# Another order of the setup loads and a token-major first gate weight in a four-layer hybrid kernel

### What does this kernel compute?

```python
# block 1, twice: three branches and an output product
h = rms_norm(x, norm_g); proj = h @ w_in              # 1024 x 8704
...
x = x + merged @ w_out
# x = rms_norm(x, final_norm_g), then block 2, twice:
x = x + 0.5 * swiglu(rmsnorm(x, ffn1_norm[l]), ffn1_w_gu[l], ffn1_w_down[l])
x = x + hybrid_mixer(rmsnorm(x, mix_norm[l]), ...)
x = x + 0.5 * swiglu(rmsnorm(x, ffn2_norm[l]), ffn2_w_gu[l], ffn2_w_down[l])

def swiglu(h, w_gu, w_down):                          # w_gu: 1024 x 5632
    gate, up = jnp.split(h @ w_gu, 2, axis=-1)
    return (jax.nn.silu(gate) * up) @ w_down
```

### What was edited?

At the start, the broadcast rows of parameters and the two constant tables move behind the first four weight pieces in the sync engine's queue (the broadcasts were issued by ScalarE's), and both first weights are split ahead of the second row tile of x. At each feed-forward entry the first weight's products are made by row tile, tokens on the partitions: row tile 0 (`g0h`, `g0l`) before the second row tile is normed, row tile 1 in the weight's own step; the result is gated in that form and transposed back (`gt`) after the second weight. Seven of the 18 unread products go. The placement of the second block's pieces in the ring is searched in another way.

```diff
-        out += [("xt", m, 1, 0), q(3, 1)] + xe(3) + [("sq", m, 3), ("nl", m, 0, 0), ("rs", m, 1),
-                ("xt", m, 1, 1), ("nl", m, 0, 1), ("kb", m, 0), ("rn", m, 1), ("kb", m, 1), ("xm", m, 1, 0), ("xm", m, 1, 1), ("sh", second),
-                ("nl", m, 1, 0), ("nl", m, 1, 1), ("sl", second)]
+        out += [("xt", m, 1, 0), q(3, 1)] + xe(3) + [("sq", m, 3), ("nl", m, 0, 0), ("nl", m, 0, 1),
+                ("sh", second), ("g0h", first[1]), ("rs", m, 1), ("xt", m, 1, 1), ("g0l", first[1]), ("rn", m, 1), ("kb", first[1]), ("xm", m, 1, 0), ("xm", m, 1, 1), ("nl", m, 1, 0), ("nl", m, 1, 1), ("sl", second)]
...
         out.append(("gu", f, j))
+        if j == 1:
+            out.append(("gt", f))
...
 FIRST = [("sq", 0, 0), ("sq", 0, 1), ("xt", 0, 0, 0), ("xt", 0, 0, 1), ("rs", 0, 0), ("sq", 0, 2), ("xt", 0, 1, 0),
-         ("sq", 0, 3), ("rs", 0, 1), ("xt", 0, 1, 1), ("rn", 0, 0), ("xm", 0, 0, 0), ("xm", 0, 0, 1),
-         ("nl", 0, 0, 0), ("nl", 0, 0, 1), ("rn", 0, 1), ("warm",), ("sh", ("in", 0)), ("xm", 0, 1, 0), ("xm", 0, 1, 1),
-         ("sl", ("in", 0)), ("dh", 0), ("sh", ("in", 1)), ("nl", 0, 1, 0), ("nl", 0, 1, 1), ("sl", ("in", 1)), ("dh", 1)]
+         ("sq", 0, 3), ("rs", 0, 1), ("xt", 0, 1, 1), ("rn", 0, 0), ("sh", ("in", 0)), ("xm", 0, 0, 0),
+         ("xm", 0, 0, 1), ("nl", 0, 0, 0), ("nl", 0, 0, 1), ("rn", 0, 1), ("warm",), ("sh", ("in", 1)), ("sl", ("in", 0)),
+         ("dh", 0), ("sl", ("in", 1)), ("dh", 1), ("xm", 0, 1, 0), ("xm", 0, 1, 1), ("nl", 0, 1, 0), ("nl", 0, 1, 1)]
...
-            def load_tables():
-                sp.dma_start(const[:, EARLY:SHARED], a["consts"][:, EARLY:SHARED]).then_inc(setup_tables.sem, 16)
-                sp.dma_start(const_1, a["consts"][:, SHARED:SHARED + ONCE]).then_inc(setup_tables.sem, 16)
+            def load_parameters():
...
+            def load_shared():
+                for name, table, dst, n in (("attn_subln_g", par1, PAR1["subln"], A_V),
...
+                    sp.dma_start(table[:, :, dst:dst + n], a[name].partition_broadcast(P))\
+                     .then_inc(setup_shared.sem, 16)
...
                     if n == 2 and before is None:
-                        load_tables()
+                        load_parameters()
...
             head((0, 0), None)
+            load_shared()
...
+            def first_high(L, m, t, acc, w):
+                for h in range(2):
+                    pe.wait_ge(*x_high(L, 4 * m + 2 * t + h + 1))
+                    for k in range(4 * h, 4 * h + 4):
+                        for part in range(2):
+                            pe.matmul(acc, h_high[:, k, t * P:(t + 1) * P], w[part][:, k, :],
+                                      start=(k == part == 0), stop=False)
...
+            def g0_high(L, f):
+                arrived(L, ("gu", f, 0))
+                first_high(L, 2 * f, 0, claim(L, ("gu", f, 0), 0)[:, 0:256], weights_split(L, ("gu", f, 0), KD, 256))
...
+            def keep_busy(L, f):
+                acc = claim(L, ("gt", f))
+                w = weights_split(L, ("gu", f, 0), KD, 256)[0]
+                for _ in range(11):
+                    pe.matmul(acc[:, 0:256], w[:, 0, 0:P], w[:, 1], start=True, stop=True)
+
+            def g0_turned(L, f):
+                acc = claim(L, ("gt", f))
+                pe.wait_ge(*drained(L, ("gu", f, 0), 0))
+                for t in range(TT):
+                    mm = turn(acc[:, t * P:(t + 1) * P], ffn_gate[:, 0, t * P:(t + 1) * P])
+                mm.then_inc(fills(L, ("gt", f)), 1)
```

More of the change, by code:

```diff
@@ L29 @@
+import itertools
 import math
@@ L97, in boundary @@
     else:
-        out += [("xt", m, 1, 0), q(3, 1)] + xe(3) + [("sq", m, 3), ("nl", m, 0, 0), ("rs", m, 1),
-                ("xt", m, 1, 1), ("nl", m, 0, 1), ("kb", m, 0), ("rn", m, 1), ("kb", m, 1), ("xm", m, 1, 0), ("xm", m, 1, 1), ("sh", second),
-                ("nl", m, 1, 0), ("nl", m, 1, 1), ("sl", second)]
+        out += [("xt", m, 1, 0), q(3, 1)] + xe(3) + [("sq", m, 3), ("nl", m, 0, 0), ("nl", m, 0, 1),
+                ("sh", second), ("g0h", first[1]), ("rs", m, 1), ("xt", m, 1, 1), ("g0l", first[1]), ("rn", m, 1), ("kb", first[1]), ("xm", m, 1, 0), ("xm", m, 1, 1), ("nl", m, 1, 0), ("nl", m, 1, 1), ("sl", second)]
     return out + [("xu", i) for i in range(4) if scaled]
-BOUNDARY = {"sh", "sl", "wl", "dl", "sq", "xt", "rs", "rn", "kb", "xm", "nl", "dh"}
+BOUNDARY = {"sh", "sl", "wl", "dl", "sq", "xt", "rs", "rn", "kb", "xm", "nl", "dh", "g0h", "g0l"}
 def quarters(last):
@@ L298, in banks_of @@
     if k == "gu":
-        return [2 * (step[2] % 2), 2 * (step[2] % 2) + 1]
+        return [2 * (step[2] % 2), 2 * (step[2] % 2) + 1] if step[2] else [0]
+    if k == "gt":
+        return [4]
     if k == "u":
@@ L336, in piece_of @@
         return ("gu", step[1], step[2])
+    if k in ("g0h", "g0l"):
+        return ("gu", step[1], 0)
     if k == "dn":
@@ L377, in __init__, with placed @@
         mixer = range(len(before), len(steps) - len(after))
-        def placed(pieces, n, shift, since):
+        def placed(pieces, n, later, shift=1):
             to, last, haste = {}, [i - n for i in range(n)], 0.0
             for m, p in enumerate(pieces):
-                k = sorted(range(n), key=last.__getitem__)[shift if since <= m < since + n - shift else 0]
+                k = sorted(range(n), key=last.__getitem__)[shift if m in later else 0]
                 if last[k] >= first[p]:
@@ L388, in placed @@
                 to[p], last[k] = k, at[self.last[p]]
-            return last != sorted(last), haste, to
+            return last != sorted(last), haste, to, sorted(range(n), key=last.__getitem__)
         def places(pieces, n):
-            ways = [placed(pieces, n, shift, since) for shift in range(n) for since in range(n, len(pieces))
-                    if first[pieces[since]] not in mixer]
+            if blk and n == RING:
+                free = [m for m, p in enumerate(pieces) if p[0] == "gu" and 4 <= p[2] <= 16]
+                single = [range(m, m + k) for m in free for k in (1, 3)]
+                ways = [placed(pieces, n, {*a, *b}) for a, b in itertools.combinations(single, 2)
+                        if max(a) + 4 <= min(b)] + [placed(pieces, n, {*a}) for a in single]
+                return min((w for w in ways if w), key=lambda w: (w[3][:2] != [0, 1], w[1]))[2]
+            ways = [placed(pieces, n, range(since, since + n - shift), shift) for shift in range(n)
+                    for since in range(n, len(pieces)) if first[pieces[since]] not in mixer]
             ways = ways if blk else ways[::-1]
@@ L426, in __init__ @@
             if freed:
-                later = [i for s, i in at.items() if max(freed) < i < first[p] and s[0] != "dh" and piece_of(blk, s)]
+                later = [i for s, i in at.items() if max(freed) < i < first[p] and s[0] not in ("dh", "g0h", "g0l") and piece_of(blk, s)]
                 here = max(here, min(later) if later else max(freed))
@@ L891, in used @@
             if step[0] == "gu":
-                return filled(L, step, 1)
+                return filled(L, step, 1 if step[2] else 0)
             if step[0] == "wl":
@@ L902, in build @@
         m_low = Signal("m_low", 4, 4)
-        hid_done = Signal("hid_done", 0, 2 * FT)
+        hid_done = Signal("hid_done", 0, 2 * (FT - 1))
         hid_hi_done = Signal("hid_hi_done", 0, 2 * FT)
@@ L1044, in load_tables @@
                         at += rows
+            def load_shared():
+                for name, table, dst, n in (("attn_subln_g", par1, PAR1["subln"], A_V),
+                                            ("fox_b_f_2", par2, PAR2["f_bias"], 8),
+                                            ("dn_dt_bias_2", par2, PAR2["dt_bias"], 8),
+                                            ("dn_a_log_2", par2, PAR2["neg_a"], 8),
+                                            ("dn_o_norm_2", par2, PAR2["o_norm"], HD)):
+                    sp.dma_start(table[:, :, dst:dst + n], a[name].partition_broadcast(P))\
+                     .then_inc(setup_shared.sem, 16)
+                sp.dma_start(lam_rows, a["attn_lambda"].rearrange("l r d -> (l r d)").partition_broadcast(P))\
+                  .then_inc(setup_shared.sem, 16)
+                sp.dma_start(pos_i[:, :], a["positions_2"][0].rearrange("(t p) -> p t", p=P),
+                              allow_slow_non_contiguous=True).then_inc(setup_shared.sem, 16)
+                sp.dma_start(const[:, EARLY:SHARED], a["consts"][:, EARLY:SHARED]).then_inc(setup_tables.sem, 16)
+                sp.dma_start(const_1, a["consts"][:, SHARED:SHARED + ONCE]).then_inc(setup_tables.sem, 16)
             load_rows(0, 0, "norm_g", 8, setup_gain)
@@ L1176, in root_row, with first_low, g0_low @@
                   .then_inc(fills(L, ("rn", m, t)), 1)
[L1179 to L1186, removed]
+            def first_high(L, m, t, acc, w):
[5 more added lines that the diff above has]
+                                      start=(k == part == 0), stop=False)
```

(55 more changed lines are left out.)

### Where does the old version spend its time?

The page is one execution under the profiler, slowest core; times in us unless marked ns, Lnnn a source line. Parts: engine busy times, 40 slices in busy tenths (PEclk is TensorE's granted clock), DMA queues, the critical chain, the costliest instruction groups (busy, mean ns, idle before and its releaser), DMA issues.

```text
span 2039.9 us, 36559 instructions
## 1 busy us (share of the span) xinstructions
PE 1999.3 (98%) x15621; PEld 1807.4 (89%) x15621; DVE 1323.7 (65%) x1734; ACT 904.9 (44%) x1282; POOL 184.6 (9%) x218
## 2 busy tenths in 40 slices
PE   7999999999999999999999999999999999999998
PEld 7999989999988889899988888888897999888887
DVE  5675674675877677745436777777678545358765
ACT  4544444444454446553423444444455543324443
POOL 1300014000100001301111000000013011110000
PEclk9999999999999999999999999999999999999999
DMA  6454545454556554333324566566653333245664
GB/s 223 165 167 166 166 165 181 156 174 159 188 164 187 186 173 164 125 105 106 118 75 159 170 195 193 165 186 187 192 174 115 114 116 105 84 133 165 196 188 134
DMA packets 347737, 320.42 MB, mean 157 GB/s; under 512 B 9931, under 2 KB 317752, under 8 KB 347576
## 3 DMA queue, kind: packets, MB, share of 16 engines
q1 hardware_dynamic: 345800, 317.60, 48.4%
q10 hardware_dynamic: 1776, 0.48, 0.1%
HBM read 317.01 MB, written 1.05 MB: 156 GB/s over the span
## 4 chain that ended last, share of the span: by engine, by line
PE 93%; DVE 3%; ACT 2%; issue 1%; DMA 1%; POOL 0%; SPq 0%; DVEq 0%; POOLq 0%; ACTq 0%
PE banks L1134 18%; PE banks L1135 17%; PE banks L1136 17%; PE banks L1204 16%; PE banks L1203 7%; PE banks L1129 6%; PE banks L1613 3%; PE banks L1155 3%; DVE ring_low L2070 1%; ACT ring_high L1752 1%; PE banks L1206 1%; PE banks L1344 1%; DMA ring<-in_w_in 1%; PE banks L1331 1%; DVE scratch L2070 0%
## 5 line engine op out<-in xcount | busy, mean ns | idle before, releaser
L2070 DVE TENSOR_TENSOR ring_low<-ring,ring_high 128x2048 fp32r<-128x2048 f32 x284 | 658.0, 2318 | 352.3 <-ACT ring_high L1752 350.9
L1752 ACT ACTIVATE ring_high<-ring 128x2048 fp32r<-128x2048 f32 x284 | 542.3, 1911 | 222.1 <-PE banks L1136 175.6
L1204 PE MATMUL banks<-hT_low,ring_high 128*128 128x512 f32 x1376 | 475.0, 396 | 0.0
L1134 PE MATMUL banks<-hT_low,ring_high 128*128 128x256 f32 x1408 | 408.6, 290 | 0.0
L1136 PE MATMUL banks<-hT_low,ring_low 128*128 128x256 f32 x1408 | 397.7, 282 | 0.0
L1135 PE MATMUL banks<-hT_low,ring_high 128*128 128x256 f32 x1344 | 380.0, 283 | 0.0
L1203 PE MATMUL banks<-hT_low,ring_low 128*128 128x256 f32 x1204 | 335.8, 279 | 0.0
L1204 PEld LDWEIGHTS banks<-hT_low,ring_high 128*128 128x128 f32 x1376 | 248.3, 188 | 47.9
L1134 PEld LDWEIGHTS banks<-hT_low,ring_high 128*128 128x128 f32 x1408 | 269.4, 191 | 5.2 <-issue 2.6
L1136 PEld LDWEIGHTS banks<-hT_low,ring_low 128*128 128x128 f32 x1408 | 269.3, 191 | 0.0
L1135 PEld LDWEIGHTS banks<-hT_low,ring_high 128*128 128x128 f32 x1344 | 257.5, 192 | 0.6 <-issue 0.5
(11 more groups left out here) (213 smaller groups left out, 2575.9 us busy)
## 6 DMA issues: line engine op xcount, KB each, us to landing
ring<-in_w_in SPq DMA_DIRECT2D x122, 1024.0 KB, 4.9
ring<-in_ffn_w_gu SPq DMA_DIRECT2D x176, 512.0 KB, 4.6
ring<-in_ffn_w_down SPq DMA_DIRECT2D x44, 1024.0 KB, 4.8
ring<-in_w_out SPq DMA_DIRECT2D x16, 1024.0 KB, 4.8
ring<-in_w_branch SPq DMA_DIRECT2D x12, 1024.0 KB, 4.9
ring<-in_w_br_mla SPq DMA_DIRECT2D x4, 1024.0 KB, 4.9
ring<-in_w_br_fox SPq DMA_DIRECT2D x4, 1024.0 KB, 4.9
ring<-in_w_br_dn SPq DMA_DIRECT2D x4, 1024.0 KB, 4.9
```

What stands on the lines that cost most here:

```text
L1134: pe.matmul(acc, lhs[0], rhs[0], start=start, stop=False)
L1204: mm = pe.matmul(acc[:, :], lhs(k)[0], h_pair[:, :, k], start=(k == 0), stop=(k == KD - 1))
L1752: return act.activation(o, i, ACT.Copy)
L2070: return dve.tensor_tensor(o, i0, i1, op)
```

### How fast was the old version?

| | before |
|---|---|
| median of 3 runs | 2042.32 us |
| profiled execution | 2041.69 us, span 2039.9 us |
| mean granted TensorE clock | 0.997 |
| TensorE busy | 1999.3 us (98%) |
| VectorE / ScalarE / GpSimd busy | 1323.7 / 904.9 / 184.6 us |
| HBM read | 317.01 MB, 156 GB/s over the span |
| chain that ended last | TensorE 93%, VectorE 3%, ScalarE 2% |

### What was expected?

The prediction took TensorE, busy 98% of the span, to bound the kernel. Gains of 1.3 us at the start and 4.6 us at four feed-forward entries summed to 5.9 us, giving 2036.4 us, range 2031.5 to 2040.5.

### Faster or slower?

New time over old: 0.9946, so faster.

The changed kernel takes 2031.24 us (median of 5 runs, 2029.89 to 2032.01) against 2042.32 us (median of 5 runs, 2040.89 to 2044.45): 11.1 us less, a ratio of 0.9946 with a 95% interval of 0.9935 to 0.9957.

What follows compares the result with a forecast made beforehand.

Steps and rivals of the forecast that it cites:

- the start: Before the first product: earlier weight landing, partly offset by the new order, puts first product near 19.2; 1.3 us gained.
- the entries: Four feed-forward entries: second gate weight starts 1.4 us earlier, less 0.25 for two new transposes; about 1.15 each, 4.6 us.
- The root row: At an entry: 16 + 8 products and transposes push it from 1118.29 to about 1119.2, row tile 1 by 0.9 us.
- The first weight's landing: At the start: broadcasts and tables no longer share the DMA engines, so the weight lands near 12.5 instead of 16.18.
- The clock dip: After the wait at the start: 0.65 over 4.53 us, left in place, so no gain counted.
- the sum: Whole kernel: start's 1.3 us plus the four entries' 4.6 us, 5.9 us gained.
- The order of the first steps: At the start: a normed tile between the two splits lengthens landing to first product from 4.3 to about 6.7 us.
- The strongest way to slower: Weight lands near 16, start loses 2.4 us; delayed row tile eats entries' gain, adds 1 us each: 2048.7 us; slower 0.05.

### Why was the prediction wrong about the start and right about the entries?

The gain has two parts of about equal size, and the traces part them. Of the 10.4 us by which the changed kernel's traced run is ahead at its end, 5.37 us are there by the first layer's transposes at 57 us. Their main cause is that the first weight lands 6.1 us earlier, because six small broadcasts and a row of positions no longer run beside it on ScalarE's queue: with these seven loads alone put back there, the weight's split began at 16.06 us again, instead of 10.07. The rest of the gain comes with the four feed-forward entries. The forecast had 1.3 us for the start and 4.6 us for the entries.

- **The entries, forecast at 4.6 us: right in the mechanism, a little low.** With the start as before and only the entries and the second block's ring places changed, the kernel took 2036.19 us against 2041.87, 5.7 us less; in the changed kernel's trace the four feed-forward stages gain 5.4 us. From the last output quarter's addition to the second gate weight's second product it is 10.47 us before and 8.80 after at the entry near 1116 us: 1.67 us, of which the transposes take back 0.23 by the third weight (16.06 and 14.62 us). That was forecast as 1.4 less 0.25. The mechanism is the one named: 24 products of row tile 0 moved into a wait, and the second weight now waits 0.39 us for its low split on VectorE. The root row was pushed back by 0.63 us instead of 0.9.

- **The first weight's landing, forecast near 12.5 us: the step that failed.** The forecast gave this number without a working, and no run shows such a landing. The weight landed in time for a split at 10.07 us. The forecast of what follows it was good: 6.7 us from landing to first product, measured 6.54. So the first product ran at 16.61 us instead of the 19.2 forecast, 2.6 us of the miss. The forecast named two causes of the earlier landing, the broadcasts and the tables, and it is only the first of them: with the seven small loads put back on ScalarE's queue and everything else as changed, the split began at 16.06 and the first product ran at 22.08 us; with the two tables put back ahead of the third weight, 10.32 and 16.33. Bytes mislead here, since the tables are 1.2 MB and the seven loads 0.48 MB. What the seven loads are is many packets and early: 1776 packets, issued from the first microsecond on, beside x and the first weight, while the tables stand behind the first two weights in the same queue. With the seven loads there, 176 GB/s (kernel before) and 181 GB/s (changed kernel with them put back) were moved from 5 to 10 us; without them 336.

  The Trainium skill says in "DMA: Bandwidth & Descriptors", section "Issuing engines are not separate DMA queues", that loads issued from different engines run on the same 16 DMA engines and interleave, so that issuing from another engine saves only its issuing time. The traces agree: from 5 to 10 us both queues moved packets, 441 of the sync engine's and 720 of ScalarE's, and a queue of its own did not keep the broadcasts out of the first weight's way, which landed 6 us later.

- **The clock dip, which the forecast left in place without a reason: also wrong.** Before, TensorE waited 3.27 us ahead of its first product and the granted clock was 0.65 from 20.47 to 25 us. After, it waited 0.63 us and the clock was 1.00. Runs between: with the new loads alone a wait of 1.33 us, clock 1.00; with the new order of the first steps alone 4.27 us, 0.51; with the seven loads put back on ScalarE's queue 4.70 us, 0.50. With unread products filling that wait in the kernel before, and 378 GB/s still moving, the clock was 1.00. So an earlier weight also removes the dip. The stretch from the first product to the transposes at 57 us fell from 36.88 to 35.38 us, 1.5 us that the sum lacked; with the wait filled and nothing else changed it was 35.70 us, so 1.2 us of it are shown to be the dip's.

- **The order of the first steps was rightly priced as a cost by itself**, 2.4 us in the forecast. Alone in the kernel before, it took 2043.64 us against 2041.87, and was 2.15 us behind at 57 us. With the new loads alone the kernel was 4.13 us ahead there; with both, 5.37. The two together are worth 3.4 us more than the sum of the parts (4.13 − 2.15 = 1.98), since splitting both weights ahead of the second row tile pays only when the weights are there. These are readings of one trace each.

- **The strongest way to slower, that the weight still lands near 16 us**, is what the changed kernel with the seven loads back on ScalarE's queue shows: 2.3 us behind the kernel before at 57 us (59.66 against 57.36), where 2.4 us were forecast. Its second half did not come: that the delayed row tile would eat the entries' gain and add 1 us at each. In this run's trace the four feed-forward stages still gain 1.62, 1.17, 1.37 and 1.39 us on the kernel before.

By the traces the terms are 5.37 us at the start and 5.06 after it; 2.6 + 1.5 of the start's 5.37 us are the miss. The whole times agree: 11.1 us less 5.7 for the entries leaves 5.4 for the start.

What stays open is by which step the seven loads hold the weight back. In the kernel before their packets took 2.1 us of each DMA engine (5.3% of the first 40 us), less than the 6 us by which the first weight was late, and the engines were busy only 0.54 of the time from 5 to 10 us. With the loads put back on ScalarE's queue, the sync engine's queue moved 441 packets in those 5 us, and 1475 with only the tables put back; the 720 packets beside the 441 held 0.02 MB and took 7.4% of the engines' time. So it is neither their bytes nor the time that their packets took. The making of their packets, or its order against the weight's, may be it; no run here parts that, and none has the same loads ahead of the weights in the sync engine's own queue.

### What carries over to other kernels?

In a kernel's first microseconds, do not price a load by its bytes alone; ask what it starts beside and how many packets it makes. Put small broadcasts behind the first weights, even if another engine could issue them. A wait removed ahead of the first products may be worth more than its length, as the clock of what follows is in it; look for a fallen granted clock right behind the wait. And test a reordering together with the load it depends on: by the traces at 57 us the same order lost 2.15 us with the late weight and gained 1.24 with the early one.

### What did the runs show of the hardware that was not expected?

- 0.48 MB of broadcasts on ScalarE's queue delayed a 1 MB weight on the sync engine's by 6 us, while with 1.2 MB of tables right behind the first two weights its split began 0.25 us later.
- The granted clock from 20.47 to 25 us was 0.65 behind a wait of 3.27 us (kernel before), 0.62 behind 2.78 (entries alone changed), 0.51 behind 4.27 (order of the first steps alone) and 0.50 behind 4.70 us (broadcasts back on ScalarE's queue), and 1.00 behind 0.63 (changed kernel), 1.14 (tables put back) and 1.33 us (new loads alone). The DMA traffic differed as well, 372 to 408 GB/s in the first four and 83 to 104 in the last three; what speaks against it as the cause is the kernel before with its wait filled by unread products, 1.00 at 378 GB/s.
- The second block's first weight took between 5.51 and 6.33 us from its issue to its split in these traces, on the path. That takes back up to 0.8 us of a gain made earlier: the changed kernel's lead fell from 5.37 to 4.67 us there (564.78 against 560.11 us). In the kernel before, with 5.51 us, the split waited for TensorE and not for the landing.
